# Four more modulation units on VectorE, made in the linear-attention scan and not in the value slabs; one wait moved behind two weight splits

**Profile.** How to read it: one execution, slowest core, us unless ns; L and a number is a source line. 1 busy time by engine, 2 the same in 40 slices (tenths; PEclk the granted TensorE clock), 3 DMA queues, 4 the chain that set the end, 5 groups by cost and what they waited for, 6 DMA issues and landing times.

```text
span 2529.4 us, 35914 instructions
## 1 busy us (share of the span) xinstructions
PE 2455.5 (97%) x13906; PEld 2001.1 (79%) x13906; DVE 1614.8 (64%) x1716; ACT 1044.2 (41%) x1128; POOL 246.1 (10%) x433
## 2 busy tenths in 40 slices
PE   6899999989999999999998999999899999999998
PEld 3578888778788788788776877797788888888887
DVE  2246665477767677675566765565887778665565
ACT  3223334363333433333453355584634343343342
POOL 0021111000010010000002132200011001000000
PEclk8999999999999999999999999999999999999999
DMA  9999998868988888978868964457577667656554
GB/s 360 365 291 335 323 320 295 298 220 283 311 271 271 311 280 264 320 267 262 277 231 281 322 207 162 159 185 268 183 238 260 223 225 265 222 178 212 186 200 168
DMA packets 457632, 651.30 MB, mean 257 GB/s; under 512 B 15416, under 2 KB 318328, under 8 KB 455864
## 3 DMA queue, kind: packets, MB, share of 16 engines
q1 hardware_dynamic: 428416, 551.83, 65.5%
q0 software_dynamic: 26752, 96.73, 11.0%
q10 hardware_dynamic: 2360, 1.32, 0.2%
HBM read 634.39 MB, written 15.43 MB: 257 GB/s over the span
## 4 chain that ended last, share of the span: by engine, by line
PE 60%; DMA 16%; DVE 11%; ACT 6%; issue 4%; ACTq 1%; SPq 0%; DVEq 0%; POOL 0%
PE PS L1352 14%; DMA RAW<-in_w_mlp 9%; PE PS L1433 9%; PE PS L1434 9%; PE PS L1435 9%; PE PS L1355 7%; DVE WLO L1953 6%; ACT WHI L1678 5%; PE PS L1381 2%; DMA RAW<-in_w_o_na 2%; DVE X L2021 2%; DMA RAW<-in_w_o_gla 2%; DMA RAW<-in_w_qkvg_gla 1%; DMA RAW<-in_w_qkv_na 1%; DMA SCR<-in_w_ada 1%
## 5 line engine op out<-in xcount | busy, mean ns | idle before, releaser
L1953 DVE TENSOR_TENSOR WLO<-RAW,WHI 128x2048 fp32r<-128x2048 f32 x382 | 871.1, 2293 | 603.8 <-ACT WHI L1678 596.1
L1678 ACT ACTIVATE WHI<-RAW 128x2048 fp32r<-128x2048 f32 x382 | 726.9, 1913 | 714.3 <-DMA RAW<-in_w_mlp 489.8
L1352 PE MATMUL PS<-HM,WHI 128*128 128x512 f32 x2560 | 648.5, 395 | 2.6 <-issue 1.7
L1352 PEld LDWEIGHTS PS<-HM,WHI 128*128 128x128 f32 x2560 | 459.5, 189 | 101.9 <-issue 16.4
L1433 PE MATMUL PS<-WHI,HID 128*128 128x512 f32 x1152 | 452.8, 393 | 11.5 <-DVE WLO L1953 11.5
L1434 PE MATMUL PS<-WLO,HID 128*128 128x512 f32 x1152 | 449.7, 390 | 0.0
L1435 PE MATMUL PS<-WHI,HID 128*128 128x512 f32 x1152 | 449.3, 390 | 0.0
L1355 PEld LDWEIGHTS PS<-HM,WLO 128*128 128x128 f32 x2560 | 348.5, 190 | 27.5 <-DVE WLO L1953 2.3
L1355 PE MATMUL PS<-HM,WLO 128*128 128x256 f32 x2560 | 356.9, 282 | 0.6 <-DVE WLO L1953 0.6
L1433 PEld LDWEIGHTS PS<-WHI,HID 128*128 128x128 f32 x1152 | 217.0, 188 | 64.0 <-issue 15.5
L2021 DVE SCALAR_TENSOR_TENSOR X<-X,CS 128x1024 f32<-128x1024 f32 x210 | 259.8, 1278 | 1.2
(11 more groups left out here) (257 smaller groups left out, 1857.0 us busy)
## 6 DMA issues: line engine op xcount, KB each, us to landing
RAW<-in_w_mlp SPq DMA_DIRECT2D x256, 1024.0 KB, 5.9
ADW<-in_w_ada SPq DMA_DIRECT2D x122, 1024.0 KB, 10.3
X<-in_w_ada POOLq DMA_DIRECT2D x192, 256.0 KB, 4.1
RAW<-in_w_qkv_na SPq DMA_DIRECT2D x46, 1024.0 KB, 8.2
RAW<-in_w_qkvg_gla SPq DMA_DIRECT2D x32, 1024.0 KB, 5.4
SCR<-in_w_ada SPq DMA_DIRECT2D x16, 1024.0 KB, 11.5
RAW<-in_w_o_na SPq DMA_DIRECT2D x16, 1024.0 KB, 6.1
RAW<-in_w_qkvg_gla SPq DMA_DIRECT2D x32, 512.0 KB, 5.2
```

The source lines that it names most:

```text
L1352: return mm(bank[:, 0:2 * T2], hi[:, k, P * b:P * b + P], act[:, kc, 0:2 * T2], start=first, stop=False)
L1678: actv(WHI[:, 2 * s + u, 0:n], RAW[:, u, 0:n], ACT.Copy).then_inc(hi_done, 1)
L1953: tt(WLO[:, 2 * s + u, 0:n], RAW[:, u, 0:n], WHI[:, 2 * s + u, 0:n].bitcast(f32), ALU.subtract).then_inc(lo_done, 1)
```

**Timings so far.**

- median of 3 runs: 2530.18 us (2522.79 to 2531.29)
- the profiled execution: 2531.19 us
- its span, first to last instruction: 2529.4 us
- busy: PE, DVE, ACT, POOL: 2455.5, 1614.8, 1044.2, 246.1 us
- moved by DMA: 651.30 MB, mean 257 GB/s

**Computes.**

```
m = silu(cond) @ w_ada[l] + b_ada[l]          # 2048 -> 6*2048, per layer
sh1, sc1, g1, sh2, sc2, g2 = split(m, 6)
h = rmsnorm(x) * (1 + sc) + sh                # before a sublayer
x = x + g * rmsnorm(y)                        # after it
GLA: q, k, v, g = split(h @ w_qkvg); o = scan(q, k, v, decay) forward + backward
     y = (headnorm(o) * silu(g)) @ w_o
```

**Patch.** The units 62 to 65 of PE's numbering, one in each value slab, are dropped from PE. A further quad `QS` takes four units. Its 16 tiles are made by DVE in the scan items: tile 2n after `gate(n)` (and the `save` that follows it in even items), tile 2n + 1 after `mask(n)` in odd items and at the end of the item in even ones. POOL loads its tiles from within the loop that stores the final states. PE sums it at step 18, point 2, and ACT stores it right after. `X` is read back only then, so `return_x` stands behind the loop on POOL, ahead of the load of `GHEAD`. The wait for `x_parked[1]` moves from ahead of the first value slab to ahead of the first value tile, which is behind the splits of the slab's last two weight tiles and of the next slab's first one. The other edits renumber the units; the quads together cover the same columns.

```diff
-        SKIP_V = SKIP + QU
+        SKIP_V = SKIP + 2 * QU
...
-        FROM1 = QV + 1
+        QS = QV + 1
+        FROM1 = QS + 1
...
-        A_WO1 = A_QKV1 + NB
+        A_WO1 = A_QKV1
...
-        QUAD_UNITS += [A_WO1 + SKIP, A_MLP1 + SKIP_V, A_END - QU]
+        QUAD_UNITS += [A_WO1 + SKIP, A_WO1 + SKIP + QU, A_MLP1 + SKIP_V, A_END - QU]
...
-        ..., PLAN_V = ..., ((0,), (1,), (2,), (3,))
+        ..., PLAN_V = ..., ((), (), (), ())
...
-                   (64, 80, A_WO1, QV), (80, 88, 88 - SKIP_V, FROM1), ...
+                   (64, 80, A_WO1, QS), (80, 88, 88 - SKIP_V, FROM1), ...
...
-        PICKS, PICKS_V = CB[:, 1408:1472], SCR[:, 2 * S4 + 2048:2 * S4 + 2112]
-        QUADS_VB = psum[7]
+        PICKS, PICKS_V = CB[:, 1408:1472], SCR[:, 2 * S4 + 3840:2 * S4 + 3904]
+        QUADS_VB, QUADS_SB = psum[7], psum[4]
@@ gla_tensor, turn_out
                     pe.wait_ge(gla_saved, ITEMS)
+                    pe.wait_ge(quad_row, QS + 2)
@@ gla_tensor, between
                     if n == ITEMS and p == 1:
                         outer(n - 1)
+                    if n == ITEMS and p == 2:
+                        pe.wait_ge(sem("gla_exps"), ITEMS)
+                        quad_rows(QS, 3, QUADS_SB, PICKS_V)
@@ gla_scalar, n == ITEMS, behind the head norm's root
+                    quad_store(QS, QUAD_UNITS[QS], QUADS_SB, QROW_V)
@@ gla_vector
                     if n and not t:
                         save(n - 1)
+                    scan_tile(2 * n)
                     if n + 1 < ITEMS:
                         log_gates(n + 1)
                     mask(n)
                     if t:
+                        scan_tile(2 * n + 1)
                         save(n - 1)
...
                     evacuate_keys((r - R_QK) // 2)
+                if 0 <= n < ITEMS and not t:
+                    scan_tile(2 * n + 1)
@@ gla_pool
             pool.wait_ge(sem("gla_in"), 5 * 16)
+            quad_load(QS, 0)
+            quad_load(QS, 1)
             rotate(0)
-            return_x(FROM1)
             for i in range(GLA_H):
                 for x in range(4):
                     pool.wait_ge(sem("gla_fcopied"), 4 * i + x + 1)
                     pool.dma_start(new_gla[...], FINAL[x % 2]).then_inc(gla_final_out[x % 2], 16)
+                    for k in ((4 * i + 2, 4 * i + 3), (), (4 * i + 4,), (4 * i + 5,))[x]:
+                        if k < KC:
+                            quad_load(QS, k)
                 if i + 1 < GLA_H:
                     rotate(i + 1)
                     ...
+            return_x(FROM1)
             pool.wait_ge(sem("gla_qk_turned"), ITEMS)
             pool.wait_ge(sem("gla_kend"), GLA_H)
             pool.dma_start(GHEAD, ...)
@@ vector
+            def scan_tile(k):
+                quad_tile(QS, k, QUAD_SLOT[k], QUAD_SLOT[:k].count(QUAD_SLOT[k]))
...
                     split_lo(m + 1 + part // 2, 1 - part // 2, UNIT, (part % 2,))
                     k = 4 * n + part - 2
+                    if k == 0:
+                        dve.wait_ge(x_parked[1], 16 * 2)
                     if k >= 0:
                         value_tile(k)
...
-            dve.wait_ge(x_parked[1], 16 * 2)
             for n in range(YN):
```

More of the change, by code:

```diff
@@ L263, in build_program @@
         prompt_xn, sample_xn = sem("prompt_xn"), sem("sample_xn")
-        PLAN_WO0, PLAN_WO, PLAN_V = ((0,), (1,), (), ()), ((0,), (1,), (), ()), ((0,), (1,), (2,), (3,))
+        PLAN_WO0, PLAN_WO, PLAN_V = ((0,), (1,), (), ()), ((0,), (1,), (), ()), ((), (), (), ())
         PLAN_MLP = ((0,), (1,), (), ())
@@ L273, in build_program @@
         FLUSHES = [(A_QKV0, 32, A_WO0, 0), (32, 40, 40 - SKIP0, FROM0), (40, 64, 64 - SKIP0 - 2 * QU, FROM0 + 2),
-                   (64, 80, A_WO1, QV), (80, 88, 88 - SKIP_V, FROM1), (88, A_END, A_MLP1, FROM1 + QUADS1)]
+                   (64, 80, A_WO1, QS), (80, 88, 88 - SKIP_V, FROM1), (88, A_END, A_MLP1, FROM1 + QUADS1)]
         FLUSH_AT = {(0, 0): 0, (0, 3): 1, (1, 0): 2, (2, 0): 3, (2, 3): 4, (3, 0): 5}
@@ L930, in build_program, with gla_vector @@
         SILU = {R_G + 3: (0, 1), R_G + 4: (2, 3), R_G + 5: (4,), R_G + 6: (5,), R_G + 7: (6,)}
-        def gla_vector(dve, link, split_lo, evacuate, value_tile):
+        def gla_vector(dve, link, split_lo, evacuate, value_tile, scan_tile):
             ts, tt, stt = nc.vector.tensor_scalar, nc.vector.tensor_tensor, nc.vector.scalar_tensor_tensor
@@ L1076, in gla_vector, with gla_pool @@
             out_lo(3)
-        def gla_pool(pool, value_quad, return_x):
+        def gla_pool(pool, value_quad, quad_load, return_x):
             tt = nc.gpsimd.tensor_tensor
@@ L2307, in _ @@
                 value_slab(n)
-            gla_vector(dve, link, split_lo, evacuate, value_tile)
+            gla_vector(dve, link, split_lo, evacuate, value_tile, scan_tile)
             for n in range(YN):
@@ L2423, in value_quad @@
                     quad_load(QV, k)
-            gla_pool(pool, value_quad, return_x)
+            gla_pool(pool, value_quad, quad_load, return_x)
             pool.wait_ge(h_ready, 4 * 5)
```

**Estimate beforehand.** PE, busy nearly all of the span, was taken as the bound. The terms 7.9 + 7.8 - 1.1 + 0.6 = 15.2 us gave a median of 2515 us, with 2507 to 2523 for 8 in 10.

**After the run.** Faster: a run takes 0.55% less time than it did.

The changed kernel takes **2516.15 us** (median of 6 runs, 2511.63 to 2517.92) beside 2530.73 for the kernel before (6 runs, 2522.79 to 2533.89): ratio 0.9945, 95% interval 0.9928 to 0.9962, which is 14 us less by the ratio and 14.6 between the medians. Beside the last experiment it ran again and stood at 0.9928 (0.9914 to 0.9943), 18 us less. Both intervals hold the 15.2 us of the forecast's sum (0.9940). The profiled span went from 2529.4 to 2515.6 us.

A forecast was written before the change was run, and what follows sets the result against it.

The forecast's parts named there:

- The wait moved: First value slab: PE no longer stalls for a split, saving 7.8 us, 5.0 of wait and 2.8 of low clock.
- If the clock falls somewhere near anyway: First value slab: the condition for the lower end, 5.0 us, of the gain from moving the parking's wait.
- Four units out of PE: Value slabs: four units at 1.97 us each leave PE, saving 7.9 us; slabs go from 23.9 to 21.9 us.
- the 0.6 for `QV`'s last tile: Sum of `QV`: PE's 0.59 us wait for the last tile goes, counted as 0.6 us gained (0 to 0.6).
- with DMA and DVE not far behind: Value slabs: they go at PE's pace; DVE has some 5 us free and DMA is at 0.91.
- The scan's tiles: Scan items: 16 DVE tiles of 2.5 us fit DVE's idle gaps and cost PE nothing if loaded in time.
- Rival 3: Scan: odd items' tiles land late, each costing landing time beyond 9.6 us, four times; chance 0.11, 0.05 slower than before.
- not beside: Scan: the tiles' gaps lie before and behind POOL's rotation, so the sum of times stays the same.
- The sum over partitions: Added on PE for the scan quad: 1.07 us, 1.1 lost with restart, waiting for nothing.
- The end of the stage: Steps 18 to 21: late `GHEAD` and ACT's `quad_store` are covered; 0 us taken, 1.2 lost at most.
- rival 2: Value slabs: the parking still gates PE, so the 7.8 us return in part or whole, 2519 to 2523; chance 0.06.
- Rival 1: Value slabs fall to DVE or DMA; three keep their pace, 5.9 us are lost, 2521; chance 0.12.

The follow-up runs named there:

- the last experiment: Changed kernel with `GHEAD` loaded ahead of the return of X and the scan quad's copy and stores moved into an idle gap of ACT: 2513.81 us, ratio 0.9933.
- the wait alone: Kernel before with only the parking's wait moved to the first value tile: 2521.52 us, ratio 0.9969.
- the wait back: Changed kernel with the parking's wait put back ahead of the first value slab, so units and scan quad only: 2522.06 us, ratio 0.9969.
- late loads: Changed kernel with an odd item's tile loads issued two final states later, an even item's first one later: 2531.12 us, ratio 1.0012.
- double tiles: Changed kernel with DVE adding each scan tile but the first a second time: 2524.20 us, ratio 0.9984.

**Why the prediction was right, point by point.**

- **The wait moved: 7.8 us priced, 7.0 measured.** The 15 steps do go from 11.23 to 3.4 us. In the run with the wait alone DVE is then later for `QV`'s last tile than PE is (wait 2.3 for 0.6, so -1.7), and the wait of 0.9 for ACT ahead of the gates, which I had not counted, vanishes. With the units out as well the place is worth 7.05. "If the clock falls somewhere near anyway" was a fair end of the interval: in three of the eight executions of the changed kernel and its variants it was low at the slab's start, which cost 1.6 us.
- **Four units out of PE: 7.9 us priced, with the 0.6 for `QV`'s last tile 8.5; measured 10.6.** A slab went from 23.85 to 21.76 us (21.9 predicted), so a unit cost 2.09 us and not the 1.97 of its own rows, 8.4 for four. The rest is what else ends there and the sum missed: the 0.9 ahead of the gates, and (with the wait back) 0.8 of the slow stretch. The *reason* was half of it. I wrote that the slabs go at PE's pace, "with DMA and DVE not far behind"; over the four slabs DMA was not behind at all. Freed PE time with the same bytes lasted two slabs and was then waited for. The step holds for this change because the units' bytes go with their matmuls, which the prediction had only as a reassurance.
- **The scan's tiles: 0 priced, 0 measured**, to 0.02 us. The slack of an odd item was put at 2.8 us and is 3.4 by the late loads; the double tiles find its end too. Rival 3 did not come, but it is real: two final states later on POOL's queue, the change is lost. Its price was wrong in both directions: three odd items pay 3.6 to 4.7 us and the last only 1.2, and the low clock behind the waits comes on top. POOL's second rotation, which no tile meets, is as long as before (its first instruction 2.43 us, 2.42 in the earlier trace rows). That the tiles lie "not beside" a rotation was wrong for the first one (the rows with 1.82 and 0.90 us above); it cost PE nothing, as the value stretch is 134.64 us with the scan's tiles and without. The Trainium skill, "SBUF — State Buffer", section "Who interferes with whom", says that a DVE instruction with two SBUF inputs contends with a GpSimd instruction that reads SBUF. The trace agrees where a split runs beside the second rotation: 2.43 us an instruction there, 0.46 beside small ones.
- **The sum over partitions: 1.1 priced, 1.07 measured**, and PE does not wait for it.
- **The end of the stage: 0 priced, about 0.6 lost.** `GHEAD` came late by 0.93 us and cost nothing, as forecast. What I took as covered, the wait and the four stores of `quad_store` on ACT, was not: I looked for the cover at the split of step 21, and the bill came at the silus and the output's turns, PE's wait going from 0.3 to 0.87.
- **The parking no longer gates PE**: rival 2 is out, the first tile starting 1352.86 without a wait. Rival 1 as well: the slabs take 21.76 us and PE waits for no split in them, though DVE, at 20.3 of 21.77 us, had only 1.5 us to spare (1.1 predicted).

Together: 7.0 + 10.6 - 1.1 - 0.6 = 15.9 us, less 1.6 where the clock is low at the slab's start, against 15.2 predicted. Errors of both signs met in the sum: the wait was put too high by 0.8, the units and the end of `QV` too low by 2.1, the end of the stage too cheap by 0.6, and the clock at the slab's start, which no term had, takes 1.6 in one execution and nothing in another. That the total lies within 1 us of the forecast is in part luck. The last column of the table is 2.4 us longer with the scan quad than without (means 904.04 of eight and 901.65 of four executions), of which the sum and the turns explain 1.7; with its own spread of 3 to 6 us the rest stays open.

**What to carry to other kernels.**

An engine at 100% is not by itself the bound: take its work out and keep the bytes, then keep the work and take the bytes out, and see whether either alone moves the end; here the bytes alone gave 2.5 us, PE's work alone nothing, and both 10.6. Work put into idle gaps of another engine was free here as long as it fitted the gaps, so count the gap that is left and the point where the bound engine collects the excess. And a stall on the matmul engine can cost more than its length: behind 4.8 and 5.1 us the clock was low for a while, behind 2.3 (the wait alone) and 3.56 (late loads) it was not.

**What was not expected of the hardware.**

- The transfers of the units slowed the other loads of the slabs: the tiles' loads of 256 KB landed in 5.9 us at the median beside them and in 4.0 with an eighth of them.
- The same instructions behind the same idle time (1.45 us ahead of the first value matmul) ran at granted clock 1.00 in nine profiled executions and near 0.5 in three, a difference of 1.59 us each time. The Trainium skill, "TensorE: Matmul & The Clock Gate", section "Part 1: The HAM clock gate", says of a kernel's start that the number of slow matmuls of one kernel differs from run to run. The trace agrees, and shows it in the middle of a kernel: eight slow steps in one execution of the changed kernel and none in the other.
- The first value matmul, ahead of which PE's list is the same in all, starts at times that differ by 6.6 us over twelve executions, half of what the change gains; why is open. Within the stretches that PE fills, equal code agrees to 0.05.
